# Placing every large SBUF buffer of a two-layer transformer trunk at a multiple of 512 bytes

**Trace summary.** The page is one execution under the profiler, slowest core; times in us unless marked ns, Lnnn a source line. Parts: engine busy times, 40 slices in busy tenths (PEclk is TensorE's granted clock), DMA queues, the critical chain, the costliest instruction groups (busy, mean ns, idle before and its releaser), DMA issues. The chain is left out here.

```text
span 3521.2 us, 43297 instructions
## 1 busy us (share of the span) xinstructions
PE 3176.7 (90%) x15498; PEld 2614.6 (74%) x15498; DVE 1549.7 (44%) x3375; ACT 1181.0 (34%) x2349; POOL 64.8 (2%) x111
## 2 busy tenths in 40 slices
PE   8998576888899999999899757998998899999999
PEld 6887576666688888888788555776777788888887
DVE  3132766565323132323543066887885323132323
ACT  5232332453212121212443064665663212121211
POOL 0000000000000000000000140000000000000000
PEclk9999687999999999999999677999999999999999
DMA  4343101322112122211363602211201112121212
GB/s 144 107 107 102 34 25 43 65 64 78 42 48 90 42 72 60 69 57 48 87 173 102 127 19 53 65 33 33 64 2 54 42 48 90 42 75 57 79 48 96
DMA packets 266161, 236.79 MB, mean 67 GB/s; under 512 B 44296, under 2 KB 206088, under 8 KB 265960
## 3 DMA queue, kind: packets, MB, share of 16 engines
q1 hardware_dynamic: 265960, 234.18, 23.9%
HBM read 188.80 MB, written 45.15 MB: 66 GB/s over the span
## 5 line engine op out<-in xcount | busy, mean ns | idle before, releaser
L442 PE MATMUL ffn_acc<-m_hi,ffn_w_hi 128*128 128x512 f32 x1408 | 438.5, 392 | 18.8 <-DVE ffn_w_lo L523 18.8
L442 PE MATMUL ffn_acc<-m_lo,ffn_w_hi 128*128 128x512 f32 x1408 | 439.2, 393 | 0.0
L442 PE MATMUL ffn_acc<-m_hi,ffn_w_lo 128*128 128x512 f32 x1408 | 438.0, 392 | 0.0
L523 DVE TENSOR_TENSOR ffn_w_lo<-ffn_raw,ffn_w_hi 128x1024 fp32r<-128x1024 f32 x88 | 107.8, 1225 | 747.7 <-ACT ffn_w_hi L482 747.7
L482 ACT ACTIVATE ffn_w_hi<-ffn_raw 128x1024 fp32r<-128x1024 f32 x88 | 93.3, 1060 | 760.3 <-PE ffn_acc L442 747.2
L1120 PE MATMUL in_acc<-in_w_hi,in_hT_hi 128*128 128x512 f32 (+1 forms) x832 | 330.7, 398 | 0.0
L1122 PE MATMUL in_acc<-in_w_hi,in_hT_lo 128*128 128x512 f32 (+1 forms) x832 | 324.9, 391 | 0.0
L1121 PE MATMUL in_acc<-in_w_lo,in_hT_hi 128*128 128x512 f32 (+1 forms) x832 | 324.4, 390 | 0.0
L442 PEld LDWEIGHTS ffn_acc<-m_hi,ffn_w_hi 128*128 128x128 f32 x1408 | 265.4, 189 | 78.2 <-DVE ffn_w_lo L523 19.6
L442 PEld LDWEIGHTS ffn_acc<-m_hi,ffn_w_lo 128*128 128x128 f32 x1408 | 265.1, 188 | 59.5
L442 PEld LDWEIGHTS ffn_acc<-m_lo,ffn_w_hi 128*128 128x128 f32 x1408 | 265.3, 188 | 58.4
(11 more groups left out here) (296 smaller groups left out, 5285.9 us busy)
## 6 DMA issues: line engine op xcount, KB each, us to landing
ffn_d_raw<-in_ffn_w_down SPq DMA_DIRECT2D x176, 256.0 KB, 2.8
ffn_raw<-in_ffn_w_gate SPq DMA_DIRECT2D x44, 512.0 KB
ffn_raw<-in_ffn_w_up SPq DMA_DIRECT2D x44, 512.0 KB
in_raw<-in_hy_w_in SPq DMA_DIRECT2D x56, 256.0 KB
proj<-in_nat SPq DMA_DIRECT2D x40, 256.0 KB
in_raw<-in_nsa_w_in SPq DMA_DIRECT2D x40, 256.0 KB
at_qa<-at_turned SPq DMA_DIRECT2D x320, 0.5 KB
at_qa<-q1T_hi SPq DMA_DIRECT2D x16, 264.0 KB
```

Source lines behind the costliest of these rows:

```text
L442: ins = nc.tensor.matmul(acc[:, m, half, :].rearrange("p (t c) -> p t c", c=P), w[:, m, k, :], h[:, half * S:(half + 1) * S, k, :], start= ...
```

**Starting point.**

- time, median of 3 runs: 3524.17 us (3521.8 to 3530.64)
- span of the profiled execution: 3521.2 us (the profile gives no other time of it)
- PE busy: 3176.7 us, 90% of the span
- DVE busy: 1549.7 us, 44%
- ACT busy: 1181.0 us, 34%
- mean granted clock of TensorE: 0.943
- L442, the gate and up products of both layers: 3 x 1408 matmuls, 1315.7 us busy
- L462 to L464, the down products of both layers: 3 x 704 matmuls, 821.7 us busy

**Task.**

```python
for layer in range(DEPTH):                      # DEPTH = 2
    h = rms_norm(x, attn_norm[layer])
    if layer % 2 == 0:
        x = x + hybrid_mixer(h, ...)            # hgrn2 on 512 channels, dilated attention on 512
    else:
        x = x + nsa_mixer(h, ...)
    h = rms_norm(x, ffn_norm[layer])
    x = x + (jax.nn.silu(h @ w_gate) * (h @ w_up)) @ w_down
```

**Patch.**

`to_line` takes a gap from the stack, so that the next buffer begins at a multiple of 512 bytes. It is called ahead of every buffer of at least 4,096 bytes in a partition, ahead of `mixed` and `m0_hi`/`m1_hi`, and ahead of the pairs that `parts` makes. No instruction, size or order is changed. In layer 0 the gap behind `o_ss` is 384 bytes.

```diff
@@ -53,6 +53,16 @@
 D_FF = -(-8 * DM // (3 * 256)) * 256
 
 
+LINE = 512
+
+
+def to_line(nc, ctx, name):
+
+    over = -(-nc.sbuf_base // 32) * 32 % LINE
+    if over:
+        ctx.enter_context(nc.sbuf_tensor(f"{name}_gap", [P, (LINE - over) // 4], F32))
+
+
 class Stage:
 
 
@@ -71,6 +81,8 @@
         return done
 
     def sb(self, name, shape, dt=F32):
+        if 4 * math.prod(shape[1:]) >= 8 * LINE:
+            to_line(self.nc, self.ctx, f"{self.name}_{name}")
         return self.ctx.enter_context(self.nc.sbuf_tensor(f"{self.name}_{name}", shape, dt))
 
     def ps(self, name, shape, dt=F32):
@@ -2322,9 +2334,12 @@
 
     with ExitStack() as whole:
         def sb(ctx, name, shape, dt=F32):
+            if 4 * math.prod(shape[1:]) >= 8 * LINE:
+                to_line(nc, ctx, name)
             return ctx.enter_context(nc.sbuf_tensor(name, shape, dt))
 
         def parts(ctx, name, shape):
+            to_line(nc, ctx, name)
             return [ctx.enter_context(nc.sbuf_tensor(f"{name}_{part}", shape, F32R)) for part in ("hi", "lo")]
 
         x_sb = sb(whole, "x_sb", [P, TT, DM])
```

**Forecast.** TensorE, busy 90% of the span, was taken to bound the kernel. Gate/up of layer 0 (11.0 us) and its recurrence (1.5 us) summed to 12.5 us, taking 3524.2 to 3511.7 us, range 3500 to 3518.

**After the run.** The kernel now needs 0.58% less time.

The time fell from 3524.17 us (3519.61 to 3531.1, five runs) to 3508.07 us (3501.34 to 3512.17, five runs): ratio 0.9942, 95% interval 0.9918 to 0.9967, or 11.6 to 28.9 us less. The gain is clear of the noise and small, about half a percent.

A forecast was written before the change was run, and what follows sets the result against it.

The forecast's parts named there:

- The size: Layer 0 gate/up: 5.2 ns lost by each matmul against layer 1, 11.0 us for all 2,112, all reaching the end.
- the 8.0 of the forecast: L462 line, first to last matmul: layer 0 takes 594.9 us, layer 1 586.9, over 1,536 gate/up products.
- The step that failed: Layer 0 gate/up: streamed 512-byte runs of `m0_lo` straddling lines cost; shifted weights, contiguous rows, DVE and ACT operands do not.
- The recurrence: Layer 0 recurrence: 640 products streaming shifted 512-byte runs lose 4 ns each, 2.6 us; waits hide part, 1.5 us counted.
- the 12.5 of the forecast: Whole kernel: the summed gain in us, from layer 0's gate/up and recurrence, with nothing counted for attention.
- The way to the other side: Layer 0 recurrence and attention: equal offsets make engines collide, 3% of roughly 600 us, 18 us, time 3530; slower 0.03.

**Why the prediction held, and where its reason failed.**

**The main cause.** Of the 16.1 us between the medians, the trace shows 9.9 us in layer 0's feed-forward (730.5 to 720.6 us), where the pitch of the gate and up matmuls fell from 231.9 to 226.7 ns and that of the down matmuls stayed. They were slow because `m0_hi`, the high part of the activations that they stream, lay at a multiple of 512 bytes and the weights they load lay 128 bytes past one. A kernel in which both lie 128 bytes past a multiple, with nothing aligned, runs them at full rate (355 in 80 us against 346) and took 3513.78 us against the 3525.87 of the kernel before beside it. A kernel with both streamed parts aligned and only the stage's buffers shifted by 128 is slow again (346 in 80 us, and 233.3 ns a matmul over the stretch in which the kernel before has 231.9). One with the streamed high part at 0 and all else 256 bytes past a multiple is at full rate (355). And it is the weight loads, not the other users of the shifted buffers: in the trace before, six matmuls in a row take the same 231.8 to 231.9 ns each whether VectorE, ScalarE or the DMA is active for under 2% of their time or for over half of it.

**The size was right.** The forecast took 5.2 ns for each gate/up matmul from a comparison of the two feed-forward stages of the kernel before, same code and different addresses, and got 11.0 us for all 2,112. Over the 1,536 behind the first group of tiles it measured 8.1 us against the 8.0 of the forecast; the 576 of the first group gave 1.8 us instead of 3.0, so the stage gave 9.9. The missing 1.2 us are the clock: in the first 6 us of the stage TensorE did 20 matmuls at a mean granted clock of 0.73 before and 15 at 0.54 after, and five matmuls at 232 ns are 1.2 us. The forecast time was 3511.7 us, the measured one 3508.07. A price read off a twin needs no reason: any explanation by which layer 0 would become like layer 1 gives the same 11.0 us, so the number does not speak for the one that was given.

**The step that failed is the reason: "I take the straddled runs to cost, and shifted weights, contiguous rows ... not to".** Runs that straddle a 512-byte line cost nothing here (226.7 ns with every streamed run straddling). Shifted weights do cost when the stream is not shifted alike, and contiguous rows are not exempt. The down products, which looked like proof that contiguity protects, were fast because both their operands were shifted by the same 128 bytes. Evidence against the reason stood in the trace of before. In gate/up the products with `m0_hi`, whose runs straddle nothing, had medians of 392 and 393 ns, against 396 for those with `m0_lo` and 389 for all in layer 1. And the output projection of layer 0 streams contiguous rows, and its medians were 393 to 397 ns where its twin in layer 1 has 389. The prediction's comparison of twins was made for one stage only.

**The terms.** The recurrence was given 1.5 us and gave nothing: its 128-column products had a median of 275 ns before and after. The forecast had read their means of 313 and 300 ns; 106 of 384 and 49 of 256 matmuls took over 300 ns, up to 553, at a mean granted clock of 0.85 from 388 to 590 us. It priced the straddling, which turned out to cost nothing. The output projection of layer 0 was not in the sum and gave 1.9 us (107.4 to 105.5 us), about what 384 matmuls that are 4 to 8 ns shorter come to; in a single trace this stretch is not firm, since a kernel with only the 384 bytes behind `o_ss` has the same short matmuls and a stretch of 107.8 us. Together 9.9 and 1.9 make 11.8 us, at the lower end of the measured 11.6 to 28.9. That this is so near the 12.5 of the forecast is luck: a term that gave nothing and one that was left out happen to be alike. The 4.3 us from there to the medians are not assigned: single runs of one kernel differ by 11 us after and by up to 24 us before, and the kernel with only the 384 bytes behind `o_ss` took 3510.16 us, a ratio whose interval (0.9938 to 0.9974) overlaps that of the whole change (0.9918 to 0.9967).

**The way to the other side was the reverse of what happens.** It feared that equal offsets in all buffers make engines collide, in 3% of some 600 us of recurrence and attention in layer 0; from the first matmul of the one to the last of the other the trace before has 455 us (352.4 to 807.1), and 3% of that is 14 us, not 18. Equal offsets are what removed the cost, and VectorE and ScalarE show no price of them in the profile: their busy times are 1549.7 and 1551.4 us, 1181.0 and 1181.7 us.

**Left open:** what inside the chip ties the two reads together, and how large the cost is for one pair. With four of six gate/up products at differing offsets a matmul takes 231.9 ns, with six of six 233.3, with none 226.7; and among the six of the kernel before, the two whose operands lay alike were no faster than the rest. The Trainium skill (SBUF — State Buffer, "Who interferes with whom") gives TensorE two reads of SBUF, one for the streamed operand and one for weight loads, and calls them independent. In these runs they are not independent in effect: the offset between the two decides 5 to 7 ns in 227. The runs don't show where the two meet.

**What to carry to other kernels.**

Where a stage is full of matmuls, keep what is streamed and what is loaded as weights at the same offset modulo 256 bytes (differences of 0 and 256 bytes were free here, 128 was not, others are untried). Here, aligning to 512 was more than needed, and aligning the stream alone gave nothing. A small buffer (128 bytes here) allocated between large ones is enough to break it. When two twin stages of one kernel differ in speed, compare all their operands' addresses, and test the explanation on a second pair of twins before believing it.

**What the runs showed of the hardware that was not expected.**

Two things. First, the offset rule itself: 0 against 128 bytes cost 2.3% of the pitch where it held for four products of six (231.9 against 226.7 ns) and 2.9% where it held for all (233.3); 0 against 256 and 128 against 128 cost nothing.

Second, the clock of the attention stage of layer 1 took back part of the gain in the profiled execution. One 70 us window late in that stage, in the kernel before:

```profile
2552.00:2622.00 70.00, 64.73 (x391) 50.46 (x390) 61.44 (x194) 46.46 (x93) 0.00 (x0) 1.00 0.01 2
```

The same part of the stage in the kernel after, with the 40 us ahead of it:

```profile
2493.00:2533.00 40.00, 35.68 (x227) 28.60 (x227) 35.28 (x108) 24.87 (x49) 0.00 (x0) 0.99 0.32 80
2533.00:2603.00 70.00, 65.20 (x338) 49.85 (x337) 55.94 (x167) 41.00 (x82) 0.00 (x0) 0.86 0.01 1
```

And in the kernel with the gap behind `o_ss` alone, whose layer 1 buffers lie where they lay before:

```profile
2533.00:2603.00 70.00, 65.20 (x334) 49.77 (x333) 55.99 (x168) 40.96 (x82) 0.00 (x0) 0.86 0.01 1
```

The granted clock (third number from the end) is 1.00, the 2.4 GHz level, throughout the window in the kernel before; in the other two it averages 0.86, so a part of the window ran at the 1.2 GHz level, and 338 and 334 matmuls got done instead of 391. Ahead of the fall TensorE was busy 35.68 of 40 us at 0.99. Since it also happens with layer 1 laid out as before, the new addresses of layer 1 don't cause it; why it fell in these executions is not shown. The other traces add a pattern: over the same 70 us (2533 to 2603) the clock averages 0.90 in the kernel with streams and weights of layer 0 both 128 bytes past a multiple and in the one with a difference of 256, and 1.00 in the kernel before and in the one with the streams aligned and the weights shifted by 128. So in this window it fell in the four kernels whose layer 0 is fast and in neither of the two whose layer 0 is slow. With one profiled execution of each this may be chance. The 53 matmuls that are missing from the window are worth about 9.5 us at the pace of before (70 us for 391), an estimate from these rows. From its first to its last matmul the attention of layer 1 took 551.3 us before (2111.6 to 2662.9) and 559.0 after (2093.4 to 2652.4), 7.7 us more; the spans of the two profiled executions differ by 10.7 us, the medians by 16.1.
